# Router logits from two-part fp32r operands kept in PSUM

### What does this kernel compute?

```python
def rmsnorm(x, g):
    y = x * lax.rsqrt(jnp.mean(x * x, axis=-1, keepdims=True) + RMS_EPS)
    return y * g

def hier_moe(h, w_rg, b_rg, w_re, b_re, w_gate, w_up, w_down):
    hf = h.reshape(B * L, D_MODEL)
    lg = hf @ w_rg + b_rg                                   # 4 groups
    g_top = jnp.argmax(lg, axis=-1)
    le = (hf @ w_re + b_re).reshape(-1, 4, 8)               # 8 experts in each group
    le_sel = jnp.take_along_axis(le, g_top[:, None, None], axis=1)[:, 0]
    top_v, top_i = lax.top_k(le_sel, 2)
    w2 = softmax(top_v) * softmax(lg)[g_top]
    ...
    a, b = hf @ w_gate[g, e], hf @ w_up[g, e]
    y += (silu(a) * b * combine) @ w_down[g, e]

x = x + merged @ w_out
x = x + hier_moe(rmsnorm(x, g_ffn), ...)
```

### What does the change do?

The turned tile is kept as two fp32r parts: `h2T_hi`, which ScalarE rounds from PSUM, and `h2T_lo`, which VectorE forms as the difference. The router's weights are split in the same way, once. Eight products of the high part with both weight parts give 72 columns (two sets of 36), and eight products of the low part with the high weights are added to the first set. VectorE sums the two sets before it scales them. The logits `L` move from SBUF to PSUM bank 6. The first batch's second `place_slots` product moves behind the loop, and the streaming state's transposes use other banks.

```diff
             def h2_turned(t):
                 n = P if t < TILES - 1 else LAST
                 act.wait_ge(s_h2T, t + 1)
-                wait(act, s_lg, t - 1)
+                wait(act, s_lg, t)
                 for q in range(2):
                     src = ps[:, 4 + q, :].rearrange("p (k t) -> p k t", k=4)[:, :, 0:n]
-                    a = act.activation(h2T[:, t % 2, 4 * q:4 * q + 4, 0:n], src, ACT.Copy)
-                a.then_inc(s_h2c, 1)
+                    act.activation(h2T_hi[:, 4 * q:4 * q + 4, 0:n], src, ACT.Copy).then_inc(s_h2c, 1)
...
             def logit_row(t):
...
-                dve.scalar_tensor_tensor(out=L[0:n, t, :], in0=ps[0:n, 6, t * NR:(t + 1) * NR],
-                                         scalar=rstd[0:n, t:t + 1], in1=b_r[0:n, :], op0=ALU.mult, op1=ALU.add).then_inc(s_lrow, 1)
+                two = logit_terms(t, n)
+                chain(dve.tensor_reduce(both_terms[0:n, :], two.rearrange("p a n -> p n a"), AX.X, ALU.add))
+                dve.scalar_tensor_tensor(out=L[0:n, t, :], in0=both_terms[0:n, :], scalar=rstd[0:n, t:t + 1], in1=b_r[0:n, :],
+                                         op0=ALU.mult, op1=ALU.add).then_inc(s_lrow, 1)
...
+            def h2_low(t):
+                n = P if t < TILES - 1 else LAST
+                for q in range(2):
+                    dve.wait_ge(s_h2c, 2 * t + q + 1)
+                    src = ps[:, 4 + q, :].rearrange("p (k t) -> p k t", k=4)[:, :, 0:n]
+                    dve.tensor_tensor(h2T_lo[:, 4 * q:4 * q + 4, 0:n], src, h2T_hi[:, 4 * q:4 * q + 4, 0:n].bitcast(F32),
+                                      ALU.subtract).then_inc(s_h2l, 1)
...
             for n in range(2 * TILES):
                 h, t = divmod(n, TILES)
                 rows = P if t < TILES - 1 else LAST
+                if h == 1 and t >= 1:
+                    h2_low(t - 1)
                 dve.wait_ge(s_o, n + 1)
...
                     if t == EARLY + 1:
-                        place_slots(0)
+                        place_slots(0, (0,))
                     if t < TILES - 2:
                         h2_tile(t)
             dve.wait_ge(s_h2T, TILES)
-            dve.wait_ge(s_lg, TILES - 2)
+            dve.wait_ge(s_lg, TILES - 1)
             for q in range(2):
                 src = ps[:, 4 + q, :].rearrange("p (k t) -> p k t", k=4)[:, :, 0:LAST]
-                d = dve.tensor_copy(h2T[:, (TILES - 1) % 2, 4 * q:4 * q + 4, 0:LAST], src)
-            d.then_inc(s_h2c, 1)
+                dve.tensor_copy(h2T_hi[:, 4 * q:4 * q + 4, 0:LAST], src).then_inc(s_h2c, 1)
+            h2_low(TILES - 1)
+            place_slots(0, (1,))
             root2(TILES - 1)
             logit_row(TILES - 1)
...
             def logits(t):
                 n = P if t < TILES - 1 else LAST
                 if t == 0:
                     pe.wait_ge(s_wr, 1)
-                pe.wait_ge(s_h2c, t + 1)
                 wait(pe, s_lrow, t)
-                for c in range(KD):
-                    m = pe.matmul(ps[0:n, 6, t * NR:(t + 1) * NR], h2T[:, t % 2, c, 0:n], w_r[:, c, :],
-                                  start=(c == 0), stop=(c == KD - 1))
+                if t == EARLY:
+                    pe.wait_ge(s_cum, 1)
+                two = logit_terms(t, n)
+                for q in range(2):
+                    pe.wait_ge(s_h2c, 2 * t + q + 1)
+                    for c in range(4 * q, 4 * q + 4):
+                        pe.matmul(two, h2T_hi[:, c, 0:n], w_r[:, c], start=(c == 0), stop=False)
+                for q in range(2):
+                    pe.wait_ge(s_h2l, 2 * t + q + 1)
+                    for c in range(4 * q, 4 * q + 4):
+                        m = pe.matmul(two[:, 0, :], h2T_lo[:, c, 0:n], w_r_hi[:, c], start=False, stop=(c == KD - 1))
                 m.then_inc(s_lg, 1)
```

More of the change, by code:

```diff
@@ L161, in build @@
         h2 = at("h2", [P, 2, D], F32, r_w)
-        h2T = at("h2T", [P, 2, KD, P], F32, r_w + 8192)
+        h2T_hi = at("h2T_hi", [P, KD, P], F32R, r_w + 8192)
+        h2T_lo = at("h2T_lo", [P, KD, P], F32R, r_w + 12288)
         g_ffn_b = at("g_ffn_b", [P, D], F32, r_w + 16384)
-        w_r = at("w_r", [P, KD, NR], F32, r_w + 20480)
-        b_r = at("b_r", [P, NR], F32, r_w + 21632)
-        L = at("L", [P, TILES, NR], F32, r_w + 21792)
+        w_r = at("w_r", [P, KD, 2, NR], F32R, r_w + 20480)
+        w_r_hi, w_r_lo = w_r[:, :, 0, :], w_r[:, :, 1, :]
+        w_r_raw = at("w_r_raw", [P, KD, 2, NR], F32, r_w + 20480)[:, :, 1, :]
+        b_r = at("b_r", [P, NR], F32, r_w + 22784)
         squares2 = at("squares2", [P, D], F32, r_s + 4096)
@@ L206, in build @@
         g_col = const("g_col", [P, KD])
+        both_terms = const("both_terms", [P, NR])
         assert cur[0] <= r_w + 24576
@@ L269, in build @@
         ps = ctx.enter_context(nc.psum_tensor("ps", [P, 8, 512], F32))
+        L = ps[:, 6, 4 * NR:(4 + TILES) * NR].rearrange("p (t n) -> p t n", n=NR)
         s_const = sem("s_const")
@@ L338, in build @@
         s_h2c = sem("s_h2c")
+        s_h2l = sem("s_h2l")
         s_lg = sem("s_lg")
@@ L452, in runs, with logit_terms @@
             return out
+        def logit_terms(t, n):
+            return ps[0:n, 6, (t % 2) * 2 * NR:(t % 2 + 1) * 2 * NR].rearrange("p (a n) -> p a n", a=2)
         def turned(t, q, n):
@@ L550, in build @@
         FIND_BANK, FIND_AGAIN = 2, 4
+        END_BANK = (4, 1)
         @block.sync
@@ L605, in _ @@
             sp.dma_start(g_col[:], I["g_ffn"][0].rearrange("(p c) -> p c", p=P)).then_inc(s_rc, 16)
-            sp.dma_start(w_r[:, :, 0:G], I["w_rg"][0].rearrange("(p c) g -> p c g", p=P)).then_inc(s_rc, 16)
-            sp.dma_start(w_r[:, :, G:NR], I["w_re"][0].rearrange("(p c) g -> p c g", p=P)).then_inc(s_rc, 16)
+            sp.dma_start(w_r_raw[:, :, 0:G], I["w_rg"][0].rearrange("(p c) g -> p c g", p=P)).then_inc(s_rc, 16)
+            sp.dma_start(w_r_raw[:, :, G:NR], I["w_re"][0].rearrange("(p c) g -> p c g", p=P)).then_inc(s_rc, 16)
             sp.dma_start(b_r[:, 0:G], I["b_rg"][0].partition_broadcast(P)).then_inc(s_rc, 16)
@@ L1064, in _ @@
             for q in range(2):
-                op = act.activation(ends_out[:, q, :], ps[0:HIST + PH, 4 + 2 * q, :], ACT.Copy)
+                op = act.activation(ends_out[:, q, :], ps[0:HIST + PH, END_BANK[q], :], ACT.Copy)
             op.then_inc(s_sC, 1)
@@ L1503, in logit_row @@
                 dve.wait_ge(s_lg, t + 1)
+                wait(dve, s_lrow, t)
                 dve.wait_ge(s_rs2, t + 1)
-                dve.scalar_tensor_tensor(out=L[0:n, t, :], in0=ps[0:n, 6, t * NR:(t + 1) * NR],
-                                         scalar=rstd[0:n, t:t + 1], in1=b_r[0:n, :], op0=ALU.mult, op1=ALU.add).then_inc(s_lrow, 1)
+                two = logit_terms(t, n)
+                chain(dve.tensor_reduce(both_terms[0:n, :], two.rearrange("p a n -> p n a"), AX.X, ALU.add))
+                dve.scalar_tensor_tensor(out=L[0:n, t, :], in0=both_terms[0:n, :], scalar=rstd[0:n, t:t + 1], in1=b_r[0:n, :],
+                                         op0=ALU.mult, op1=ALU.add).then_inc(s_lrow, 1)
                 dve.wait_ge(s_lrow, t + 1)
+            def h2_low(t):
[5 more added lines that the diff above has]
+                                      ALU.subtract).then_inc(s_h2l, 1)
             def b3(ap, n):
@@ L1555, in place_ranks, with place_slots @@
                 chain(dve.tensor_reduce(rank[:, :, lo:hi], tmp[:, :, 0:nb, :], AX.X, ALU.add))
-            def place_slots(q):
+            def place_slots(q, ks=(0, 1)):
                 lo, hi = BATCHES[q]
-                nb = hi - lo
-                for k in range(2):
+                for k in ks:
                     placed(k, lo, hi).then_inc(s_where, 1)
@@ L1578, in _ @@
                     dve.wait_ge(s_rc, 16 * 6)
-                    dve.tensor_tensor(w_r[:], w_r[:], g_col[:].unsqueeze(2).to_broadcast((P, KD, NR)), ALU.mult).then_inc(s_wr, 1)
                     dve.memset(L[:, TILES - 1, :], 0.0)
+                    chain(dve.tensor_tensor(w_r_raw, w_r_raw, g_col[:].unsqueeze(2).to_broadcast((P, KD, NR)), ALU.mult))
+                    chain(dve.tensor_copy(w_r_hi, w_r_raw))
+                    dve.tensor_tensor(w_r_lo, w_r_raw, w_r_hi.bitcast(F32), ALU.subtract).then_inc(s_wr, 1)
                 if h == 1:
@@ L1928, in h2_turn @@
                 pe.wait_ge(s_res, TILES + t + 1)
-                wait(pe, s_h2c, t)
+                wait(pe, s_h2l, 2 * t)
                 wide = x1[0:n, t, :].rearrange("r (p c) -> r c p", c=KD)
@@ L2030, in _ @@
                 for g in range(GR):
-                    m = pe.transpose(ps[0:HIST + PH, 4 + 2 * q, g * P:(g + 1) * P], ends[:, q, g, :], ident[:])
+                    m = pe.transpose(ps[0:HIST + PH, END_BANK[q], g * P:(g + 1) * P], ends[:, q, g, :], ident[:])
             m.then_inc(s_sT, 1)
@@ L2043, in x_turn @@
                 pe.wait_ge(s_xg[u], 16 * (quarter + 1))
+                if first(it):
+                    pe.wait_ge(s_sC, 2)
```

### What does the profiler show before the change?

The page is one execution under the profiler, slowest core; times in us unless marked ns, Lnnn a source line. Parts: engine busy times, 40 slices in busy tenths (PEclk is TensorE's granted clock), DMA queues, the critical chain, the costliest instruction groups (busy, mean ns, idle before and its releaser), DMA issues. The chain is left out here.

```text
span 920.3 us, 13424 instructions
## 1 busy us (share of the span) xinstructions
PE 900.6 (98%) x4983; PEld 787.3 (86%) x4983; DVE 694.5 (75%) x914; ACT 468.1 (51%) x678; POOL 117.2 (13%) x123
## 2 busy tenths in 40 slices
PE   8999999999999999999999999899999999999995
PEld 6999999999999999999988888677777777777762
DVE  5648797777887877637831336799999999999977
ACT  6712311221111118842410324598988898888855
POOL 0000000030000000000000003423232323232210
PEclk9999999999999999999999999899999999999999
DMA  9020111111120311102431475599999999999868
GB/s 304 18 69 24 46 46 46 36 35 35 46 58 24 92 46 47 36 25 67 159 90 48 172 286 205 185 402 407 422 422 421 422 423 422 421 422 420 329 202 338
DMA packets 75122, 177.56 MB, mean 193 GB/s; under 512 B 9240, under 2 KB 46616, under 8 KB 62777
## 3 DMA queue, kind: packets, MB, share of 16 engines
q1 hardware_dynamic: 65849, 152.05, 44.1%
q0 software_dynamic: 9216, 24.75, 7.0%
HBM read 159.98 MB, written 22.47 MB: 198 GB/s over the span
## 5 line engine op out<-in xcount | busy, mean ns | idle before, releaser
L1821 PE MATMUL ps<-hT,w_hi 128*128 128x352 f32 x1344 | 328.4, 325 | 0.8 <-DVE hT L1185 0.8
L1821 PEld LDWEIGHTS ps<-hT,w_hi 128*128 128x128 f32 x1344 | 235.1, 188 | 1.8 <-DVE hT L1185 1.2
L1821 PE MATMUL ps<-hT,w_lo 128*128 128x352 f32 x672 | 218.0, 324 | 0.0
L1629 DVE TENSOR_TENSOR wgu_lo<-wgu,wgu_hi 128x1024 fp32r<-128x1024 f32 x128 | 151.0, 1221 | 7.7 <-ACT wgu_hi L1055 7.6
L1258 DVE SCALAR_TENSOR_TENSOR C<-V,w_dw,C 128x1086 f32<-128x1086 f32 x120 | 154.7, 1342 | 0.3
L1055 ACT ACTIVATE wgu_hi<-wgu 128x1024 fp32r<-128x1024 f32 x124 | 124.6, 1058 | 2.9 <-PE ps L2100 2.9
L1821 PEld LDWEIGHTS ps<-hT,w_lo 128*128 128x128 f32 x672 | 125.9, 187 | 0.0
L2095 PE MATMUL ps<-wgu_hi,XT_hi 128*104 128x512 f32 x256 | 103.3, 403 | 0.2
L2096 PE MATMUL ps<-wgu_lo,XT_hi 128*104 128x512 f32 x256 | 101.3, 396 | 0.0
L1192 DVE TENSOR_TENSOR w_lo<-w_raw,w_hi 128x1024 fp32r<-128x1024 f32 (+1 forms) x44 | 45.2, 1027 | 57.8 <-ACT w_hi L852 57.8
L1994 PE MATMUL ps<-wo_hi,hT 128*128 128x512 f32 x272 | 87.9, 399 | 0.0
(11 more groups left out here) (278 smaller groups left out, 1402.6 us busy)
## 6 DMA issues: line engine op xcount, KB each, us to landing
wgu<-in_w_gate SPq DMA_DIRECT2D x32, 1024.0 KB, 10.0
wgu<-in_w_up SPq DMA_DIRECT2D x32, 1024.0 KB, 12.4
wdn<-in_w_down SPq DMA_DIRECT2D x32, 1024.0 KB, 12.7
w_raw<-in_w_in SPq DMA_DIRECT2D x28, 512.0 KB, 3.9
yy<-YK SPq DMA_DIRECT2D x16, 512.0 KB, 7.0
xs<-in_x_prompt SPq DMA_DIRECT2D x8, 512.0 KB, 7.4
wo_raw<-in_w_out SPq DMA_DIRECT2D x8, 512.0 KB, 4.3
xr<-in_x_prompt SPq DMA_DIRECT2D x16, 256.0 KB, 2.7
```

Of the source, the lines that this page charges most:

```text
L1629: dve.tensor_tensor(wgu_lo[u][:, :, PIECES[j], :], wgu[u][:, :, PIECES[j], :], wgu_hi[j][:].bitcast(F32), ALU.subtract).then_inc(s_gl, 1)
L1821: op = pe.matmul(ps[:, bank_of(m, c), 0:CH], a[s][:, k, :], r[:, k, c * CH:(c + 1) * CH], start=(k == 0 and q == 0), stop=(k == K - 1 and ...
```

### What were the times without the change?

| | |
|---|---|
| Measured time, median of 3 (lowest to highest) | 920.9 us (920.24 to 921.09) |
| Span of the profiled execution | 920.3 us |
| TensorE matmul busy | 900.6 us (98%) |
| TensorE weight load busy (overlaps the matmuls) | 787.3 us (86%) |
| VectorE busy | 694.5 us (75%) |
| ScalarE busy | 468.1 us (51%) |
| First logits product / last logits product start | 513.1 us / 574.5 us |
| First gather of expert rows, in the chain of waits | 582.12 us, 5.19 us long |
| First transposes of gathered rows | 587.36 us |

### What did the forecast say?

TensorE was taken to bound the tiles, VectorE the stretch behind the loop up to the gather, then TensorE with the experts. 2.5 + 0.3 + 1.5 = 4.3 us, less a little absorbed idle time, gave 924.8 us, range 921.4 to 928.2.

### What happened to the run time?

The kernel now needs 0.62% more time.

The kernel after takes 926.9 us (median of 4, 924.97 to 928.09) against 920.62 us for the kernel before beside it. The ratio is 1.0062 with a 95% interval from 1.0049 to 1.0074: the change makes the kernel slower by about 0.6%. The time lies inside the forecast range, 2.1 us above the forecast 924.8.

A forecast was written before the change was run, and what follows sets the result against it.

The forecast's parts named there:

- Sixteen fp32r products cost what sixteen float32 passes cost: Router logits of each tile: sixteen fp32r products replace sixteen float32 passes of 1.70 us, expected again about 1.7 us, no gain.
- the loads set the pace: Router logits on TensorE: one pass every 0.106 us read as the pace of weight loads, 189 against 191 ns each.
- In tiles 0 to 5 VectorE's additions fit into idle time: VectorE, tiles 0 to 5: two subtractions of about 0.69 us each and a sum of about 0.25 us cost nothing.
- TensorE waits at tile 6, 2.5 us: Tile 6's logits: subtractions behind the normalised tile last to about 566.6 us; TensorE ends near 567.1 instead of 564.57.
- The 0.3 us for the sum ahead of the first choice: VectorE behind tile 6's logits: summing the two sets of logits before the first choice adds 0.3 us.
- The stretch from tile 7's residual add to the second choice grows by 1.5 us: Behind tile 6: three sums, last subtractions (0.5 us) and moved comparisons (1.3), less 0.90 idle, add about 1.5 us.
- The moved half of the slot comparisons: VectorE behind the loop: half of the 2.62 us of slot comparisons, displaced by tile 7's subtractions, costs 1.3 us there.
- A delay of the router reaches the end nearly in full: From the gather to the end TensorE is bound by the experts, so a router delay should reach the end nearly whole.
- coming back slowly from its wait: TensorE behind tile 6's wait: a slow return, allowed for only in the upper part of the range, without a size.
- the forecast 4.3: Sum of the added delays, 2.5 + 0.3 + 1.5 us, before a little idle time that absorbs some of it.

### Why was the prediction right?

The main cause of the loss is VectorE's added work in the last three tiles, not the new products. With that work left out and all fp32r products, the logits in PSUM and the added work of tiles 0 to 5 kept, the kernel took 921.52 us against 921.27 us for the kernel before (ratio 1.0004, 0.9994 to 1.0013), where the changed kernel beside it took 926.24 us (1.0061). The largest single piece is TensorE's wait for tile 6's low part. With the two subtractions of that tile ahead of its normalised rows the kernel took 924.09 us (1.0034): a change of order alone takes off 2.2 us by the medians, 0.27% by the ratios. The next piece is the scaling of the logits under a GpSimd product: with that removed as well, by a sum kept in PSUM, the kernel took 923.18 us (1.0013), another 0.9 us by the medians, 0.21% by the ratios; its size is not settled better than that. What is then left, 1.9 us by the medians (0.04 to 0.23% by the interval), is not zero. In the trace of that kernel most of it arises between the second choice, 0.6 us late, and the gather's indices, 1.8 us late, where TensorE's granted clock is 0.51 and 0.50 from 576 to 582 us against 0.71 and 1.00 in the kernel before.

Point by point:

- Sixteen fp32r products cost what sixteen float32 passes cost, and give no gain. Right: 1.70 us a tile before, 1.70 us after, with 128 weight loads of 191 and 192 ns in tiles 0 to 7 in either kernel. That the loads set the pace, which was only argued, is borne out: products that move 72 and 36 columns go at one pace, and in the last tile, whose loads have 32 columns, sixteen took 0.65 us at full clock (the kernel with the sum in PSUM), about 41 ns each. The Trainium skill, "TensorE: Matmul & The Clock Gate", section "LDWEIGHTS (loading the stationary operand)", gives the number of weight columns over 1.2 as the ns of a load. By that, an estimate from this page, 128 columns take 107 ns, and the pace in the trace agrees: 1.70 us over 16 is 106 ns. The 191 ns that the profile lists for one load are longer than this pace, as the loads overlap. For loads of 32 columns the same estimate gives 27 ns, less than the 41 measured. The change halves the passes per product and doubles the products, so the number of loads stays.

- In tiles 0 to 5 VectorE's additions fit into idle time. Right: TensorE has no wait at these tiles' low products, and the kernel that kept the additions there alone was level with the kernel before.

- TensorE waits at tile 6, 2.5 us. Right in place, cause and size: the products behind tile 6's logits came 2.23 us later although the tile itself came 0.33 us earlier, 2.56 us in all. The kernel before with this wait alone added, and no fp32r product in its router, took 926.97 us (1.0059), as much as the whole change. The pieces don't add up: the wait alone costs as much as all, and taking it away saves less than half. A likely reason, not shown by itself, is that a wait also moves what collides later and when the clock is low; the kernel with the wait alone lost 1.2 us more than the kernel before between the gathered rows and the first down product, at half clock. The 0.3 us for the sum ahead of the first choice were right as well (0.27), but in the trace they are hidden by a lead that the kernel after has since the first tile (its first logits product starts 0.50 us earlier).

- The stretch from tile 7's residual add to the second choice grows by 1.5 us. The sum was near (10.50 against 9.24 us, 1.26 more), but by luck, as its terms were not right. The moved half of the slot comparisons was taken at 1.3 us and took 0.80. The scaling was taken as unchanged and took 1.26 and 0.94 us for two tiles instead of 0.25 and 0.26. The pair of slot comparisons, which took 2.62 us beside a GpSimd product, took 1.59 us apart from GpSimd's products.

- A delay of the router reaches the end nearly in full. Roughly right: 4.53 us at the gather's indices, 3.62 us at the last expert's output, 2.8 us of the span. Of the difference 0.6 us fit the clock: behind the gather the kernel before ran at half clock (0.50 from 588 to 591 us), the kernel after in this trace did not. For the last 0.8 us no cause is shown.

- The size came out low: 924.8 us forecast, 926.9 us measured. The term that was mis-sized is TensorE "coming back slowly from its wait". It stood in the range and had no price in the sum. In the trace of the changed kernel the granted clock is half from 567 to 570 us, and the way from the products behind tile 6's logits to tile 7's residual add takes 2.25 us instead of 1.30, 0.95 us more; in a second trace of the same kernel, where the clock fell later, it takes 1.52, 0.22 us more. With TensorE kept busy through the wait the clock stayed full there and the second choice came 0.7 to 0.8 us earlier, but the clock fell later instead, and the time, 925.76 us (1.0057, 1.0040 to 1.0074), can't be told from the changed kernel's.

- That the sum fits the trace is in part luck. At the second choice the traced execution is 4.44 us late, near the forecast 4.3, but as 2.23 + 0.95 + 1.26: the unpriced clock makes up for a wait and a stretch that were set too high for this trace. What carries the median 2 us further is not settled. Further half-clock stretches stand near 580 us and, in some executions, behind the gather, and 0.4 us lies outside the span; only one execution of each set has a trace.

### What carries over to other kernels?

When work is added to an in-order engine, check the one iteration in which that engine has something extra to do, here the choice of experts at tile 6: what fits into six tiles stopped the matrix engine in the seventh, and the order of the subtractions and the row tile was worth about 2 us. For narrow products count the weight loads and their columns, not the passes or the columns that move. When an operand of VectorE moves from PSUM to SBUF, look at what GpSimd does at that moment.

### What did the runs show of the hardware?

- A VectorE operation with both tensor operands in SBUF stood still under a GpSimd product that reads SBUF, and the same operation with one operand in PSUM did not. Scaling 128x36 elements took 1.25 us with its operand in SBUF, ending 0.05 us after a GpSimd product of 1.30 us; with the operand in PSUM it took 0.26 us under the same product. The Trainium skill, "SBUF — State Buffer", section "Who interferes with whom", says that a VectorE instruction with two SBUF inputs contends with a GpSimd instruction that reads SBUF, and the later one is blocked until the first is done. The trace agrees. The slot comparisons, which read two SBUF operands as well, took 2.62 us for a pair with a GpSimd product beside them in the kernel before, and 0.79 and 0.80 us each without one. The second of these ran beside a GpSimd memset (577.34 to 580.84 us), which only writes, and was not held up. It goes the other way too: in the kernel before that GpSimd product started 0.05 us after the first comparison and took 1.91 us, against 1.30 us where it started first (the kernel without VectorE's added work in the last tiles).

- A wait of under 2 us was followed by half clock. TensorE stood idle for 1.88 us, and its granted clock was 0.50 from 567 to 570 us; with TensorE kept busy through the same wait it was 1.00 there. In all traces here the clock was low again for some us between 573 and 585 us, where TensorE had only small or filling products. Where the low stretch lies is not the same in two executions of one kernel: 0.50 and 0.96 in the stretches from 567 to 570 and 570 to 573 us in one, 0.60 and 0.83 in the other.
